# Five norm statistics over two summed chunks instead of three, and the head's matmuls in a new order

## The chip, the cores and the metric

One Trainium2 chip, one core. The metric is the time of one execution on the device in microseconds. The kernel before: median 910.09 us of three timed runs (909.78 to 912.32).

## The reference

One call runs three transformer layers over 256 tokens of width 1024, all in float32. The first layer has a pooling mixer beside attention, a convolutional gated MLP and a gated side input; the second a short convolution beside windowed attention and a SwiGLU; the third gated linear attention beside latent attention and a SwiGLU. What matters for the change are the norms ahead of the large matmuls:

```python
def rms_norm(x, g):
    xf = x.astype(jnp.float32)
    y = xf * lax.rsqrt(jnp.mean(xf * xf, axis=-1, keepdims=True) + EPS)
    return (y * g.astype(jnp.float32)).astype(x.dtype)

h = rms_norm(x, g_mix_pre[i])
proj = h @ w_in[i]          # the first matmul of the kernel, 1024 -> 2048 columns
...
return (xf - mu) * lax.rsqrt(var + LN_EPS) * g + b     # layer_norm, second and third layer
```

The mean over the 1024 features of x*x is the statistic that the change is about. It is formed in five places: for the first norm of the kernel (the head), for the norm ahead of the first layer's MLP, and for three layer norms (ahead of the second layer's MLP, the third layer's input and the third layer's MLP).

## The kernel before, in words

**Layout.** Activations lie feature by feature: a tensor of 256 tokens x 1024 features is 8 chunks of 128 partitions x 256 tokens. `pair(t, i)` is chunks 2i and 2i+1, 512 columns. Weights come as a stream of 284 units of 128 x 1024 floats in the order of their use. SyncE (SP) loads each unit into one of six slots (`raw`), ScalarE (ACT) rounds it to `w_hi`, VectorE (DVE) forms the rest `w_lo` (L1342) and raises `split_done`; TensorE (PE) uses the unit, raises `units_done`, and the slot is free. Activations are split likewise into `hi` and `lo`, and each product is three matmuls: hi x hi, hi x lo, lo x hi (L401 to L403, function `three`).

**The norms.** The matmuls are run on the operand before its division by the root. ACT writes the squares of the eight chunks to `sq` (four ACTIVATEs over a pair each, L1005). DVE sums them in `sum_squares(half)`: half 0 adds pair 1 to pair 0, half 1 adds pair 3 to pair 2 (both L1372, 512 columns) and then chunk 5 to chunk 4 (L1375, 256 columns). After that chunks 0, 1 and 4 hold the whole sum. PE sums over partitions and over these three chunks in `square_mean`, which calls `token_means` (L530): per chunk and half of the tokens one f32 matmul with a single moving column, which the trace shows as two instructions, so twelve in all, each with a weight load of 128 columns. `square_mean` waits for `sq_summed` ahead of chunk 0 and again ahead of chunk 4. DVE then adds eps (`hand_statistic`, L1386), GpSimd (POOL) takes the power -1/2 (L300), PE spreads the result over the partitions (`spread`, L549, four instructions), DVE copies it to `rinv` and multiplies the finished chunks by it when it takes them out of PSUM. Each place has half an output chunk (`out_chunk(..., half=0)`) or a whole one between `square_mean` and `spread`.

**PE's order at a norm.** `first_chunks(o, p, operand)` begins the first two output chunks of the matmul that follows the norm: the matmuls with the high part of the operand first, as ACT delivers it (`norm_hi`), then those with the low part, as DVE delivers it (`operand_ready`). At the head (operand 0) the high matmuls of unit 0 come first, then those of unit 1, each after its own `split_done`, then the low ones of both units, alternating. At the later norms the two units go together throughout.

**The head.** PE's order: `first_chunks` for units 0 and 1, `square_mean(6)`, the table of the attention bias (one f32 matmul over 384 columns, L673), `out_chunk` for unit 2, the spread, then `out_chunk` for units 3, 4 and so on to 11. From unit 4 on each waits for DVE's eviction of the chunk four units back (`evac`), since four chunks share two PSUM banks' places. DVE evicts chunk 0 after copying the table (L1690) and `rinv` (L1693), with L1703. POOL sends the table through DRAM to get `bias`, which attention needs at about 60 us. POOL's first instructions set constants, `mean_w` among them (L310 to L312). Late constants are loaded from ACT's queue after chunk 6; POOL waits for them ahead of L327, PE ahead of the pool matmuls (L693), which come after twelve chunks and two of the four token units.

The order of every engine is written out by hand in the kernel; there is no planner.

Of the kernel before, what the change touches and what calls it, by code (L numbers as in the profile page):

```python
# [11 lines left out]
ALU = mybir.AluOpType  # L12
# [3 lines left out]
P = 128  # L16
SEQ = 256
D = 1024
NCH = D // P
# [11 lines left out]
SLOTS = 6  # L31
# [71 lines left out]
def build(nc, d, out):  # L103
    with ExitStack() as ctx:
# [8 lines left out]
        w_hi = sb("w_hi", [P, SLOTS, UNIT], F32R)  # L113
        w_lo = sb("w_lo", [P, SLOTS, UNIT], F32R)
# [10 lines left out]
        sq = sb("sq", [P, NCH, SEQ])  # L125
# [21 lines left out]
        mean_w = sb("mean_w", [P, 3, P])  # L147
# [55 lines left out]
        S = {n: sem(n) for n in names}  # L203
# [6 lines left out]
        def bank(b, a=0, n=512):  # L210
            return ps[:, b, a:a + n]

        def chunk(b, c):
            return ps[:, b, c * SEQ:c * SEQ + SEQ]
# [5 lines left out]
        def pair(t, i):  # L220

            return t[:, 2 * i:2 * i + 2, :]
# [164 lines left out]
        def _(pe):  # L387
            unit, sq_count, hidden, head_count = Cursor(), Cursor(), Cursor(), Cursor()
# [6 lines left out]
            def given(last):  # L395
                last.then_inc(S["units_done"], 1)
                unit.n += 1
# [6 lines left out]

            def first_chunks(o, p, operand, hi=op_hi, lo=op_lo):

                slots = (unit.n % SLOTS, (unit.n + 1) % SLOTS)

                for part in (((0,), (1,)) if operand == 0 else ((0, 1),)):
                    pe.wait_ge(S["split_done"], unit.at(part[-1] + 1))  # L410
                    for k in range(NCH):
                        if k % 2 == 0:

                            pe.wait_ge(S["norm_hi"], 4 * operand + k // 2 + 1)
                        w = slice(k * P, k * P + P)
                        for i in part:
                            s, dst = slots[i], (o, p)[i]
                            pe.matmul(dst, w_hi[:, s, w], hi[:, k, :], start=k == 0, stop=False)  # L418
                            pe.matmul(dst, w_lo[:, s, w], hi[:, k, :], start=False, stop=False)  # L419
                for k in range(NCH):  # L420
                    if k % 2 == 0:

                        pe.wait_ge(S["operand_ready"], 4 * operand + k // 2 + 1)
                    w = slice(k * P, k * P + P)
                    m = [pe.matmul(dst, w_hi[:, s, w], lo[:, k, :], start=False, stop=k == NCH - 1)  # L425
                         for dst, s in zip((o, p), slots)]
                for last in m:
                    given(last)

            def out_chunk(o, hi=op_hi, lo=op_lo, half=None):  # L430

# [92 lines left out]
            def token_means(b, cols):  # L524

                parts = [(col, w, src) for col, w, chunks in cols for src in chunks]
                for i, (col, w, src) in enumerate(parts):
                    src = src() if callable(src) else src
                    for t in range(2):
                        m = pe.matmul(ps[:, b, col + t:col + t + 1], src[:, t * P:t * P + P], mean_w[:, w, 0:1],  # L530
                                      start=i + t == 0, stop=i + 1 == len(parts), skip_group_check=True)
                m.then_inc(S["stat_done"], 1)

            def square_mean(b):

                def src(c):
                    if c % 4 == 0:
                        sums[0] += 1
                        pe.wait_ge(S["sq_summed"], sums[0])
                    return sq[:, c, :]  # L540
                token_means(b, [(0, 0, [lambda c=c: src(c) for c in (0, 1, 4)])])
            sums = [0]

            def spread(places):

                spreads[0] += 1
                pe.wait_ge(S["tok_rinv_ready"], spreads[0])
                for i, (col, b, at) in enumerate(places):
                    m = pe.matmul(bank(b, at, P), tok_rinv[:, col:col + 1].to_broadcast([P, P]), ident[:],  # L549
                                  start=True, stop=True)  # L550
                m.then_inc(S["spread_done"], 1)
# [110 lines left out]
            for c in range(12):  # L662
                if c >= 4:
                    pe.wait_ge(S["evac"], EV_IN + c - 3)
                if c == 0:
                    first_chunks(chunk(0, 0), chunk(1, 0), 0)
                elif c > 1:
                    out_chunk(chunk(c % 4, 0))
                if c == 0:
                    pe.wait_ge(S["pool_const"], 4)  # L670
                    square_mean(6)
                    pe.wait_ge(S["consts_loaded"], 16 * len(consts))
                    pe.matmul(ps[0:HEADS, 7, 0:384], rel[:], strip, start=True, stop=True  # L673
                              ).then_inc(S["table_ready"], 1)
                if c == 2:
                    spread([(0, 6, SEQ), (1, 6, SEQ + P)])
            def moba_scores(p):
                pair_scores(p, lambda e: proj[e * 64:e * 64 + 64, 4 + p, :], lambda e: proj[e * 64:e * 64 + 64, 8 + p, :])

# [3 lines left out]
            for i in range(4):  # L683
# [4 lines left out]
                if i == 1:  # L688
# [3 lines left out]
                    for g in range(4):  # L692
                        m = pe.matmul(chunk(g // 2, g % 2), wpool[:, g, :], proj[:, g, :], start=True, stop=True)  # L693
# [64 lines left out]
            for t in range(2):  # L758
                m = pe.transpose(bank(6, t * P, P), swa_v[:, t * P:t * P + P], ident[:])
# [74 lines left out]
            for c in range(10):  # L834
# [10 lines left out]
                if c == 3:  # L845
                    for t in range(2):
                        m = pe.matmul(bank(7, t * SEQ, SEQ), proj[0:33, 2, t * P:t * P + P], w_gate[:, 0:256], start=True, stop=True)
# [27 lines left out]
            s = take()  # L875
# [3 lines left out]
            for h in range(MLA_H):  # L879
                for k in range(2):  # L880
                    w = slice(k * 512 + h * P, k * 512 + h * P + P)
                    m = three(chunk(h // 2, h % 2), w_hi[:, s, w], w_lo[:, s, w], op_hi[:, 4 + k, :],
                              op_lo[:, 4 + k, :], k == 0, k == 1)
# [4 lines left out]
            for h in range(GLA_H):  # L888
                a, r = h // 2, h % 2
# [3 lines left out]
                          start=True, stop=False)  # L893
                m = pe.matmul(bank(2 + a, r * SEQ + P, P), v0, cross[:, r, a * P:a * P + P], start=False, stop=True)
# [10 lines left out]
            s = take()  # L905
            for p in range(MLA_H // 2):
                w = slice(p * P, p * P + P)
                three(chunk(4, p), w_hi[:, s, w], w_lo[:, s, w], op_hi[:, 6, :], op_lo[:, 6, :], True, True)
            pe.wait_ge(S["gr_done"], 4)
            for t in range(2):  # L910
                a, b = op_hi[:, 6, t * P:t * P + P], op_lo[:, 6, t * P:t * P + P]
# [417 lines left out]
        def _(dve):  # L1329
# [24 lines left out]
            def chained(ins):  # L1354
                own.done(ins)
                own.settle()
# [10 lines left out]
            def sum_squares(half):  # L1367

                i = 2 * half
                sq_seen[0] += 2  # L1370
                dve.wait_ge(S["sq_ready"], sq_seen[0])
                m = dve.tensor_tensor(pair(sq, i), pair(sq, i), pair(sq, i + 1), ALU.add)  # L1372
                if half:
                    chained(m)
                    m = dve.tensor_tensor(sq[:, 4, :], sq[:, 4, :], sq[:, 5, :], ALU.add)  # L1375
                m.then_inc(S["sq_summed"], 1)
            sq_seen = [0]

            def hand_statistic(b, eps):
# [709 lines left out]
```

## Time and profile before

| | us |
|---|---|
| median of three timed runs | 910.09 (909.78 to 912.32) |
| profiled execution, its own time | 912.03 |
| its span, first to last instruction | 910.2 |
| PE busy | 888.0 (98%) |
| DVE busy | 674.2 (74%) |
| ACT busy | 509.3 (56%) |
| POOL busy | 121.2 (13%) |
| mean granted TensorE clock | 0.996 of full |

The profile is of one execution. Busy times are shares of the span. A matmul's row shows its own duration, which overlaps the next one's; how fast matmuls follow each other is seen from their starts. `PEld` rows are the weight loads, one ahead of each matmul. The time in square brackets at a row's end is the engine's idle time before it and what ended it.

### The profile page before, as it was taken

How to read it: one execution, taken by the hardware profiler on the slowest of the kernel's cores; microseconds unless marked ns; L12 is line 12 of the kernel's file. 1: busy time of each engine (PE TensorE's matmuls, PEld its weight loads, DVE VectorE, ACT ScalarE, POOL GpSimd, SP SyncE). 2: the span in 40 equal slices, each digit the busy share in tenths (PEclk: the TensorE clock that was granted, in tenths of full speed). 3: DMA queues.
4: the chain of work that ended last, by engine and by line, in shares of the span. 5: the costliest groups of instructions: out<-in, count | busy, mean ns of one | idle time of the engine just before them, and what ended most of it. 6: DMA issues, size and time to landing. Idle time of an engine off the chain costs nothing.

```text
span 910.2 us, 18112 instructions
## 1 busy us (share of the span) xinstructions
PE 888.0 (98%) x6748; PEld 840.6 (92%) x6748; DVE 674.2 (74%) x1114; ACT 509.3 (56%) x752; POOL 121.2 (13%) x78
## 2 busy tenths in 40 slices
PE   5999899999999999999999999999999999999997
PEld 5977899999999999989999999999889999999996
DVE  5975797777777866888766686789777887668665
ACT  6355644344334645967555555567387765555552
POOL 1000000000000023001232230300130023324003
PEclk9999999999999999999999999999999999999999
DMA  8863275555564655444655555444334475465531
GB/s 312 325 215 116 70 223 188 190 187 181 185 188 160 189 197 170 140 139 156 196 181 184 185 178 190 149 130 140 116 117 140 139 228 185 165 199 172 181 138 47
DMA packets 44147, 156.82 MB, mean 172 GB/s; under 512 B 5082, under 2 KB 5573, under 8 KB 43973
## 3 DMA queue, kind: packets, MB, share of 16 engines
q1 hardware_dynamic: 42336, 152.17, 51.1%
q10 hardware_dynamic: 1317, 2.43, 0.7%
q0 software_dynamic: 448, 1.59, 0.6%
q8 instruction: 32, 0.52, 0.2%
q14 instruction: 14, 0.11, 0.0%
HBM read 155.11 MB, written 1.06 MB: 172 GB/s over the span
## 4 chain that ended last, share of the span: by engine, by line
PE 91%; DVE 4%; ACT 2%; issue 1%; DMA 1%; SPq 0%; POOL 0%; DVEq 0%; POOLq 0%
PE ps L401 21%; PE ps L402 21%; PE ps L403 21%; PE ps L446 5%; PE ps L448 5%; PE ps L447 5%; PE ps L418 2%; PE ps L425 1%; PE ps L419 1%; PE ps L530 1%; PE ps L506 1%; DVE w_lo L1342 1%; PE ps L507 1%; PE ps L508 1%; PE ps L820 1%
## 5 line engine op out<-in xcount | busy, mean ns | idle before, releaser
L401 PE MATMUL ps<-op_hi,w_hi 128*128 128x258 f32 (+1 forms) x1322 | 375.0, 284 | 1.6 <-DVE op_lo L1495 1.6
L403 PE MATMUL ps<-op_hi,w_lo 128*128 128x258 f32 (+1 forms) x1322 | 372.8, 282 | 0.0
L402 PE MATMUL ps<-op_lo,w_hi 128*128 128x258 f32 (+1 forms) x1322 | 372.4, 282 | 0.0
L1342 DVE TENSOR_TENSOR w_lo<-raw,w_hi 128x1024 fp32r<-128x1024 f32 x224 | 288.3, 1313 | 23.7 <-ACT w_hi L982 21.1
L982 ACT ACTIVATE w_hi<-raw 128x1024 fp32r<-128x1024 f32 x224 | 231.5, 1052 | 71.1 <-PE ps L403 42.4
L401 PEld LDWEIGHTS ps<-op_hi,w_hi 128*128 128x128 f32 x1322 | 249.5, 189 | 5.1 <-ACT bias L1302 2.0
L402 PEld LDWEIGHTS ps<-op_lo,w_hi 128*128 128x128 f32 x1322 | 250.4, 189 | 2.0
L403 PEld LDWEIGHTS ps<-op_hi,w_lo 128*128 128x128 f32 x1322 | 249.4, 189 | 0.0
L977 ACT ACTIVATE w_hi<-raw 128x1024 fp32r<-128x1024 f32 x60 | 63.4, 1057 | 61.7 <-PE ps L403 31.3
L401 PE MATMUL ps<-mix_hi,w_hi 128*128 128x256 f32 x336 | 96.0, 286 | 0.0
L402 PE MATMUL ps<-mix_lo,w_hi 128*128 128x256 f32 x336 | 94.5, 281 | 0.0
L403 PE MATMUL ps<-mix_hi,w_lo 128*128 128x256 f32 x336 | 94.5, 281 | 0.0
L1339 DVE SCALAR_TENSOR_TENSOR w_lo<-raw,row_mean,w_hi 128x1024 fp32r<-128x1024 f32 x60 | 79.3, 1323 | 7.6 <-ACT w_hi L980 5.8
L446 PE MATMUL ps<-w_hi,mix_hi 128*128 128x512 f32 x200 | 80.2, 401 | 0.1
L448 PE MATMUL ps<-w_hi,mix_lo 128*128 128x512 f32 x200 | 79.0, 395 | 0.0
L447 PE MATMUL ps<-w_lo,mix_hi 128*128 128x512 f32 x200 | 78.9, 395 | 0.0
L980 ACT ACTIVATE w_hi<-raw,row_mean 128x1024 fp32r<-128x1024 f32 x60 | 69.2, 1153 | 2.0
L401 PEld LDWEIGHTS ps<-mix_hi,w_hi 128*128 128x128 f32 x336 | 63.2, 188 | 2.0 <-issue 1.7
L402 PEld LDWEIGHTS ps<-mix_lo,w_hi 128*128 128x128 f32 x336 | 63.3, 188 | 0.0
L403 PEld LDWEIGHTS ps<-mix_hi,w_lo 128*128 128x128 f32 x336 | 63.2, 188 | 0.0
L1116 ACT ACTIVATE proj<-proj 128x256 f32<-128x256 f32 x22 | 9.2, 419 | 88.4 <-DVE proj L1618 88.4
L1118 ACT ACTIVATE proj<-proj,shift_col 128x256 f32<-128x256 f32 x44 | 22.5, 511 | 56.3 <-DVE shift_col L1622 56.3
(283 smaller groups left out, 1103.2 us busy)
## 6 DMA issues: line engine op xcount, KB each, us to landing
raw<-in_stream SPq DMA_DIRECT2D x284, 512.0 KB, 3.8
x<-in_x SPq DMA_DIRECT2D x4, 256.0 KB, 5.5
bias<-bias_rows POOLq DMA_DIRECT2D x1, 1024.0 KB, 8.6
work<-in_last_norm SPq DMA_DIRECT2D x1, 1024.0 KB, 5.7
result<-y SPq DMA_DIRECT2D x4, 256.0 KB, 2.0
y<-in_spans ACTq DMA_DIRECT2D x1, 640.0 KB
bias<-bias_rows POOLq DMA_DIRECT2D x1, 512.0 KB, 11.9
proj<-in_gmask ACTq DMA_DIRECT2D x1, 512.0 KB
```

Of the source, the lines that this page charges most:

```text
L401: pe.matmul(o, wh, xh, start=start, stop=False, **kw)
L402: pe.matmul(o, wh, xl, start=False, stop=False, **kw)
L403: return pe.matmul(o, wl, xh, start=False, stop=stop, **kw)
L446: pe.matmul(bank(2 * t + f), a, w_hi[:, s, n], start=first, stop=False, skip_group_check=True)
L447: pe.matmul(bank(2 * t + f), a, w_lo[:, s, n], start=False, stop=False, skip_group_check=True)
L448: m = pe.matmul(bank(2 * t + f), b, w_hi[:, s, n], start=False, stop=last, skip_group_check=True)
L977: own.done(act.activation(w_hi[:, s, :], raw[:, s, :], ACT.Copy, scale=-1.0 / D, accum_out=row_mean[:, s:s + 1]))
L980: m = act.activation(w_hi[:, s, :], raw[:, s, :], ACT.Identity, bias=row_mean[:, s:s + 1])
L982: m = act.activation(w_hi[:, s, :], raw[:, s, :], ACT.Copy)
L1118: m = act.activation(gate[:, c, :], gate_n[:, c, :], ACT.Silu, bias=shift_col[:, c:c + 1])
L1339: m = dve.scalar_tensor_tensor(w_lo[:, s, :], raw[:, s, :], row_mean[:, s:s + 1], fp(w_hi[:, s, :]), ALU.add, ALU.subtract)
L1342: m = dve.tensor_tensor(w_lo[:, s, :], raw[:, s, :], fp(w_hi[:, s, :]), ALU.subtract)
```

## The change

Three edits of the order of PE, one of DVE:

- `first_chunks` for operand 0 runs unit 0 alone, its high and then its low matmuls, and after them unit 1 as a normal `out_chunk`. For the other operands it does what it did.
- The head of PE begins with six f32 matmuls of `mean_w` over 384 columns into PSUM bank 4, whose result nobody reads. They wait for the third constant of POOL.
- `square_mean(6)` and the table of the bias come after unit 2 instead of after unit 1; the spread comes in the middle of unit 3 instead of after unit 2.
- At all five places DVE's last addition takes pair 2 to pair 0 (512 columns) instead of chunk 5 to chunk 4 (256), and `sq_summed` is raised once, after it. `square_mean` waits once and reads chunks 0 and 1: eight instructions instead of twelve.

```diff
             def first_chunks(o, p, operand, hi=op_hi, lo=op_lo):
 
-                slots = (unit.n % SLOTS, (unit.n + 1) % SLOTS)
-
-                for part in (((0,), (1,)) if operand == 0 else ((0, 1),)):
-                    pe.wait_ge(S["split_done"], unit.at(part[-1] + 1))
-                    for k in range(NCH):
-                        if k % 2 == 0:
-
-                            pe.wait_ge(S["norm_hi"], 4 * operand + k // 2 + 1)
-                        w = slice(k * P, k * P + P)
-                        for i in part:
-                            s, dst = slots[i], (o, p)[i]
-                            pe.matmul(dst, w_hi[:, s, w], hi[:, k, :], start=k == 0, stop=False)
-                            pe.matmul(dst, w_lo[:, s, w], hi[:, k, :], start=False, stop=False)
+                together = 1 if operand == 0 else 2
+                outs = ((o, unit.n % SLOTS), (p, (unit.n + 1) % SLOTS))[:together]
+                pe.wait_ge(S["split_done"], unit.at(together))
+                for k in range(NCH):
+                    if k % 2 == 0:
+
+                        pe.wait_ge(S["norm_hi"], 4 * operand + k // 2 + 1)
+                    w = slice(k * P, k * P + P)
+                    for dst, s in outs:
+                        pe.matmul(dst, w_hi[:, s, w], hi[:, k, :], start=k == 0, stop=False)
+                        pe.matmul(dst, w_lo[:, s, w], hi[:, k, :], start=False, stop=False)
...
                     m = [pe.matmul(dst, w_hi[:, s, w], lo[:, k, :], start=False, stop=k == NCH - 1)
-                         for dst, s in zip((o, p), slots)]
+                         for dst, s in outs]
                 for last in m:
                     given(last)
+                if together == 1:
+                    out_chunk(p, hi, lo)
...
             def square_mean(b):
 
-                def src(c):
-                    if c % 4 == 0:
-                        sums[0] += 1
-                        pe.wait_ge(S["sq_summed"], sums[0])
-                    return sq[:, c, :]
-                token_means(b, [(0, 0, [lambda c=c: src(c) for c in (0, 1, 4)])])
+                sums[0] += 1
+                pe.wait_ge(S["sq_summed"], sums[0])
+                token_means(b, [(0, 0, [sq[:, 0, :], sq[:, 1, :]])])
...
                 if c == 0:
+                    pe.wait_ge(S["pool_const"], 3)
+                    for _ in range(6):
+                        pe.matmul(bank(4, 0, 3 * P), mean_w[:, 0, :], mean_w[:].rearrange("p a b -> p (a b)"),
+                                  start=True, stop=True)
                     first_chunks(chunk(0, 0), chunk(1, 0), 0)
+                elif c == 3:
+                    out_chunk(chunk(3, 0), half=0)
+                    spread([(0, 6, SEQ), (1, 6, SEQ + P)])
+                    out_chunk(chunk(3, 0), half=1)
                 elif c > 1:
                     out_chunk(chunk(c % 4, 0))
-                if c == 0:
+                if c == 2:
                     pe.wait_ge(S["pool_const"], 4)
                     square_mean(6)
                     pe.wait_ge(S["consts_loaded"], 16 * len(consts))
                     pe.matmul(ps[0:HEADS, 7, 0:384], rel[:], strip, start=True, stop=True
                               ).then_inc(S["table_ready"], 1)
-                if c == 2:
-                    spread([(0, 6, SEQ), (1, 6, SEQ + P)])
...
-                m = dve.tensor_tensor(pair(sq, i), pair(sq, i), pair(sq, i + 1), ALU.add)
+                own.done(dve.tensor_tensor(pair(sq, i), pair(sq, i), pair(sq, i + 1), ALU.add))
                 if half:
-                    chained(m)
-                    m = dve.tensor_tensor(sq[:, 4, :], sq[:, 4, :], sq[:, 5, :], ALU.add)
-                m.then_inc(S["sq_summed"], 1)
+                    own.settle()
+                    dve.tensor_tensor(pair(sq, 0), pair(sq, 0), pair(sq, 2), ALU.add).then_inc(S["sq_summed"], 1)
```

`own.done(ins)` counts an instruction on DVE's own semaphore, `own.settle()` waits for all counted so far, and `chained(ins)` is both.

## Rows read from the trace of the kernel before

**Rows 1.** The page, busy us (share of the span) xinstructions of PE and PEld.
```profile
PE 888.0 (98%) x6748; PEld 840.6 (92%) x6748; DVE 674.2 (74%) x1114; ACT 509.3 (56%) x752; POOL 121.2 (13%) x78
```

**Rows 2.** Waits of PE, whole span: us in total, times, longest us.
```profile
PE ps L418 <- DVE w_lo L1342: 9.3, 2, 8.7
PE ps L464 <- DVE y L1408: 2.3, 1, 2.3
```

**Rows 3.** Timeline of PE's matmuls, head: start us, us, line, out<-in, [idle before].
```profile
9.76 0.41 PE L418 MATMUL ps<-op_hi,w_hi 128*128 128x256 f32 x1
...
11.90 0.28 PE L418 MATMUL ps<-op_hi,w_hi 128*128 128x256 f32 x1
...
12.86 0.38 PE L418 MATMUL ps<-op_hi,w_hi 128*128 128x256 f32 x1 [0.57 <-DVE w_lo L1342]
...
18.11 0.81 PE L673 MATMUL ps<-work,rel 33*8 33x384 f32 x2
```

**Rows 4.** Timeline of PE's weight loads, head.
```profile
16.67 1.43 PEld L530 LDWEIGHTS ps<-mean_w,sq 128*128 128x128 f32 x12
...
18.84 0.19 PEld L401 LDWEIGHTS ps<-op_hi,w_hi 128*128 128x128 f32 x1 [0.64 <-DVE w_lo L1342]
...
21.68 0.53 PEld L549 LDWEIGHTS ps<-ident,tok_rinv 128*128 128x128 f32 x4
...
24.96 0.19 PEld L401 LDWEIGHTS ps<-op_hi,w_hi 128*128 128x128 f32 x1
```

**Rows 5.** Timeline of POOL, ACT and DVE, head and first stage.
```profile
1.02 0.21 POOL L312 MEMSET mean_w<- 128x128 f32 x1
...
8.60 2.46 DVE L1675 SCALAR_TENSOR_TENSOR op_lo<-x,vec,op_hi 128x256 fp32r<-128x256 f32 x6
...
10.50 1.06 ACT L982 ACTIVATE w_hi<-raw 128x1024 fp32r<-128x1024 f32 x1 [0.40 <-DMA raw<-in_stream]
...
11.59 3.77 DVE L1342 TENSOR_TENSOR w_lo<-raw,w_hi 128x1024 fp32r<-128x1024 f32 x3 [0.53 <-ACT w_hi L982]
...
16.94 0.42 DVE L1375 TENSOR_TENSOR sq<-sq 128x256 f32<-128x256 f32 x1
...
18.65 0.72 POOL L300 TENSOR_TENSOR tok_rinv<-tok_var,minus_half 128x2 f32<-128x2 f32 x1 [17.12 <-DVE tok_var L1386]
...
22.89 0.42 DVE L1703 TENSOR_TENSOR work<-ps,rinv 128x256 f32<-128x256 f32 x1
...
49.21 1.35 POOL L327 CAST gmask<-proj 128x1024 uint8<-128x1024 f32 x1 [23.39 <-DMA w_gate<-in_w_gate]
```

**Rows 6.** Groups by line (busy us, mean ns), then timelines, at the later norms.
```profile
L1372 DVE TENSOR_TENSOR sq<-sq 128x512 f32<-128x512 f32 x10 | 6.5, 683 | 0.3 <-ACT sq L1005 0.3
...
105.03 0.43 DVE L1375 TENSOR_TENSOR sq<-sq 128x256 f32<-128x256 f32 x1
105.53 1.42 PEld L530 LDWEIGHTS ps<-mean_w,sq 128*128 128x128 f32 x12
...
411.69 0.43 DVE L1375 TENSOR_TENSOR sq<-sq 128x256 f32<-128x256 f32 x1
412.28 1.43 PEld L530 LDWEIGHTS ps<-mean_w,sq 128*128 128x128 f32 x12
...
603.53 0.43 DVE L1375 TENSOR_TENSOR sq<-sq 128x256 f32<-128x256 f32 x1
604.89 1.43 PEld L530 LDWEIGHTS ps<-mean_w,sq 128*128 128x128 f32 x12
...
715.63 0.42 DVE L1375 TENSOR_TENSOR sq<-sq 128x256 f32<-128x256 f32 x1
715.98 1.42 PEld L530 LDWEIGHTS ps<-mean_w,sq 128*128 128x128 f32 x12
```

**Rows 7.** Windows: us, busy PE PEld DVE ACT POOL, granted clock, DMA share, GB/s.
```profile
97.30:100.50 3.20, 3.20 (x16) 2.90 (x15) 3.18 (x8) 2.27 (x6) 0.00 (x0) 0.50 0.00 0
...
677.50:680.90 3.40, 1.82 (x10) 1.25 (x9) 3.23 (x6) 2.08 (x4) 0.00 (x0) 1.00 0.47 154
```

More of the change, by code:

```diff
@@ L527, in token_means @@
                 for i, (col, w, src) in enumerate(parts):
-                    src = src() if callable(src) else src
                     for t in range(2):
```

## Prediction

> **What bounds the kernel.** I read the engine shares first: PE is busy for 98% of the span [rows 1]. Then the waits of PE over the whole span, where the reader is to see how little there is to win: two waits of the head's `first_chunks` sum to 9.3 us, 8.7 of it ahead of the first matmul, and the next longest wait anywhere is 2.3 us, ahead of the transposes at 96 us [rows 2]. So the end moves by what PE is spared and by little else. Third, the timeline of the head, engine by engine [rows 3 to 5], and last the four later norms [rows 6].
>
> In the head PE begins at 8.7 us on unit 0. The starts at 9.76 and 11.90 are ten matmuls apart, 0.214 us each, so 256 columns pass at the lower level, 1.2 GHz. The one at 11.90 takes 0.28 instead of 0.41: the clock is then at the upper level. The sixteen matmuls of unit 0 are followed by a wait of 0.57 us until 12.86 [rows 3]. What ends it is the chain of unit 1: its DMA lands at 10.50, ACT makes `w_hi`, DVE's first `w_lo` from 11.59 ends some 1.25 us later (three take 3.77) [rows 5]. No part of this chain is edited, so 12.86 stays the earliest start of unit 1. From there PE runs without a gap: 32 matmuls until 16.67, twelve statistic instructions until 18.11, the table until 18.84, 24 matmuls until 21.68, then the spread and 24 more until 24.96 [rows 3, 4].
>
> **The head, step by step.** 24 matmuls take 21.68 - 18.84 = 2.84 us, 0.118 each [rows 4]. The twelve statistic instructions (three chunks, two halves, each f32 matmul in two passes) take 18.11 - 16.67 = 1.44, or 0.12 each [rows 3, 4]. The spread takes 24.96 - 21.68 - 2.84 = 0.44. The table takes 18.84 - 18.11 = 0.73.
>
> Unit 0 alone first. If PE's clock is up at 8.74, its 16 high matmuls end at 8.74 + 16 x 0.118 = 10.63. The eight low ones need `op_lo`, whose last three pairs DVE finishes at 8.60 + 2.46 = 11.06; the last pair is used no sooner than 10.63 + 6 x 0.118 = 11.34, so nothing waits and unit 0 is over at 11.57. Then PE waits for 12.86. New times: unit 1 until 15.70, unit 2 until 18.54 (its `w_lo`, the second of the three, is there at 14.1). The statistic has eight instructions, 0.96, until 19.50. DVE's last addition starts at 16.94 [rows 5] and ends at about 17.6, long before. The table goes until 20.23, half of unit 3 until 21.65, the spread until 22.09, the other half until 23.51. Before it was 24.96: **1.45 us less**. It is eight low matmuls of unit 0 (0.95), now done inside PE's wait for unit 1, and four statistic instructions (0.48).
>
> What could be late next? POOL's root came at 18.65 + 0.72 = 19.37, 1.26 after the statistic's end [rows 4, 5]; now that is 20.76, and the spread starts at 21.65. Unit 4 needs the eviction of chunk 0: it ended at 22.89 + 0.42 = 23.31, 1.63 after the spread's start [rows 4, 5]; now 21.65 + 1.63 = 23.28, and unit 4 starts at 23.51. That leaves 0.2. Table copy and bias transfer go out some 1.4 later. SP's stream transfers hang on `split_done`, and DVE's fifth split is pushed by the longer addition, 0.27 at most; it is for unit 4, 4 us away. The late constants land at 49.2 [rows 5] while PE's pool matmuls, their first user, stand in the same stage after twelve chunks and two units, at least 24.96 + 8 x 2.84 + 2 x 2.84 = 53.4 by the row durations. Over 4 us of cover, 2.7 after the change. I take the head's gain whole.
>
> **The warm-up.** The constants it reads are set at 1.02 + 0.21 = 1.23 [rows 5], and PE waits for nothing else. The nearest row is the table's f32 matmul over 384 columns: two passes in 0.73, so 0.65 to 0.73 for one at the upper level and twice that at the lower. Six take 7.8 to 8.8 us if all run low. The clock rose 3.2 us after the first matmul in the head (8.7 to 11.9 [rows 3]). With such a rise at about 4.5, 3.2 us of low work leave 4.6 to 5.6, run in half the time: over at 6.8 to 7.3. Bounds for the delay to unit 0: none, or, if all six run low, 1.23 + 8.8 - 8.74 = 1.3 us, of which PE's 1.29 us wait before unit 1 takes all. So the warm-up costs nothing in either case, and against this profiled execution it also gives nothing: there the clock was up at 11.9, before 12.86, the moment from which a low clock would count. An execution of before in which the clock rises later pays half of what lies beyond 12.86. Bounds: 0 and half of the 3.8 us of work up to 16.67, 1.9. I take 0 against the profile and 0.3 against the median, near the row.
>
> The Trainium skill (TensorE: Matmul & The Clock Gate, Part 1) says that the array is slow by default, that activity frees the clock, and that the moment varies from run to run. One execution can't show that; by it the median of before holds a cost that its profile doesn't, which is why I do not put this term at zero.
>
> **The four later norms.** Each loses four statistic instructions, 0.48 by the head, 0.45 by these rows' own spacing (twelve loads take 1.43 with the last one's 0.19 in it, so 1.24 / 11 = 0.113). I take 0.45. But DVE's last addition grows from 256 to 512 columns, 0.43 to 0.69 (ten such additions over 512 columns took 0.683 each [rows 6]), and PE now needs it at once, where it needed it only for the last four instructions before. PE follows DVE by 0.05 (12.86 against 12.81). Norm at 105: addition until 105.72, PE from 105.77 instead of 105.53, so 0.24 is given back and 0.21 stays. At 411: until 412.38, 412.43 against 412.28, 0.30 stays. At 603: done at 604.22, PE arrives at 604.89, all 0.45 stays. At 715: 716.32, 716.37 against 715.98, 0.06 stays [rows 6]. Together **1.02 us less**. The statistic's way over DVE and POOL to the spread moves with its end, and half a unit still covers it.
>
> **Sum.** 1.45 + 1.02 = 2.47. The profiled execution took 912.03 around its span of 910.2, so it would become 909.6. The median before is 910.09, 1.9 lower than that profiled execution, and the three timed runs spread over 2.5 us, about one or two half-clock stretches: the trace has such a one of 3.2 us at clock 0.50 after the 2.3 us wait [rows 2, 7], worth up to 1.6. From the median: 910.09 - 2.47 - 0.3 = **907.3**. What this kernel's measurement can tell from no change is about 0.3%, 2.7 us, so the forecast lies on that line.
>
> **Rivals.**
> Clock gain larger: the median of before pays for a late rise in the head, up to 1.9, and the change removes it in each run. For it: the spread of the timed runs. Against: the profile shows none. 910.09 - 2.47 - 1.6 = 906.0, chance 0.2.
>
> Head gain absorbed: the 0.2 of cover over the eviction of chunk 0 is too thin, or a transfer becomes late, and PE waits at unit 4. Only the norms remain: 910.09 - 1.02 = 909.1. Against it: the splits and the constants have microseconds. Chance 0.12.
>
> The clock falls in the gap between warm-up and unit 0 (some 1.5 to 2 us). Unit 0 then runs its 16 high matmuls at 0.213, until 12.15, and the low ones until 13.1, so unit 1 starts 0.24 late: 907.9. Against it: a stretch in which PE was idle nearly half the time kept clock 1.00; for it: the stretch after the 2.3 us wait fell to 0.50 [rows 7]. Chance 0.13. The same page of the Trainium skill (the table "Why this matters for your kernels") warns of idle gaps between bursts that bring the slow clock back; by that rule the time would be this 907.9, and this trace agrees at one wait and not at another.
>
> Slower: the warm-up doesn't start at 1.2. Its six matmuls stand ahead of unit 0 in PE's order and take some 5.5 us (3.2 low, 2.3 high); unit 0 takes 2.83 more. If they begin after 12.86 - 5.5 - 2.83 = 4.5, every later microsecond is lost, and from 4.5 + 2.5 = 7.0 the kernel is slower than before. Begun at 8.7 it would be 910.09 - 2.5 + 4.2 = 911.8. For it only that the trace shows no work on PE before 8.7; against it, that nothing but the constants is waited for. Chance 0.03.
>
> The forecast has 0.52. Range for 8 in 10: 905.4 to 909.8, which takes in the clock's bound below and the absorbed head above. The line of faster by over 0.3% is 907.36: 0.33 of the forecast's 0.52, all of the clock's 0.2 and 0.03 of the falling clock's 0.13 lie below it, 0.56 in all. Slower by over 0.3% (912.8) is the slow warm-up with its full price and what I haven't thought of, 0.03. Within is the rest, 0.41.
>
> **What would show it.** In the profile after: six f32 matmuls over at about 7; unit 0 at 0.118 each from 8.74 and over at 11.6; a wait of some 1.3 us until 12.86; unit 4 at 23.5; PE's wait for the last addition of 0.2, 0.15, none and 0.4 us at the four later norms. The forecast is wrong if unit 1 starts later than 13.1, if PE waits ahead of unit 4, or if a later stage shows a wait grown by over a microsecond.

## The result, and the profile after

The changed kernel takes 909.17 us in the median of 22 runs (908.23 to 910.97) against 911.68 (909.78 to 912.95) for the kernel before in as many runs beside it. The ratio is 0.9978, 95% interval 0.9971 to 0.9984: 2.0 us less, 1.5 to 2.6. (The two medians lie 2.5 apart: the 22 executions of the kernel before fall into ten of 909.8 to 910.9 and twelve of 911.4 to 913.0, and their median stands at the edge of the second group.) A second timing of the same kernel gave 0.9982 (0.9973 to 0.9990). The forecast was 907.3, 2.8 us less, with the greater chance on a gain of over 0.3%. The kernel got faster, by less than that. Of the 1.9 us between 907.3 and 909.17, 1.6 are the base: the three runs that the forecast started from had a median of 910.09, the 22 have 911.68. The profiled execution took 909.27 around a span of 907.5, 2.76 less than the one before.

Waits of PE after, whole span (us in total, times, longest us), against [rows 2]:

```profile
PE ps L464 <- DVE y L1409: 2.3, 1, 2.3
PE ps L401 <- DVE op_lo L1496: 1.6, 1, 1.6
PE ps L664 <- POOL minus_half L313: 1.3, 1, 1.3
PE ps L529 <- DVE sq L1377: 0.9, 2, 0.7
PE ps L401 <- DVE w_lo L1344: 0.9, 1, 0.9
PE ps L416 <- DVE y L1482: 0.9, 1, 0.9
PE ps L416 <- DVE w_lo L1344: 0.9, 1, 0.9
```

The 8.7 us ahead of the first matmul have become 1.3 ahead of the warm-up (L664) and 0.9 between it and unit 0. The line to notice is the fourth: L529 is the statistic, L1377 DVE's last addition. Before, the list has no such wait.

Timeline of PE, DVE and PE's weight loads in the head after (start us, us, ...), against [rows 3 to 5]:

```profile
1.27 6.56 PE L664 MATMUL ps<-mean_w 128*128 128x384 f32 x12 [1.27 <-POOL minus_half L313]
8.69 0.39 PE L416 MATMUL ps<-op_hi,w_hi 128*128 128x256 f32 x1 [0.86 <-DVE w_lo L1344]
...
10.84 1.11 PE L423 MATMUL ps<-op_lo,w_hi 128*128 128x256 f32 x8
12.87 0.39 PE L401 MATMUL ps<-op_hi,w_hi 128*128 128x256 f32 x1 [0.92 <-DVE w_lo L1344]
...
18.67 0.95 PE L529 MATMUL ps<-mean_w,sq 128*128 128x1 f32 x8
19.55 0.81 PE L677 MATMUL ps<-work,rel 33*8 33x384 f32 x2
...
21.70 0.53 PEld L545 LDWEIGHTS ps<-ident,tok_rinv 128*128 128x128 f32 x4
...
22.92 0.42 DVE L1704 TENSOR_TENSOR work<-ps,rinv 128x256 f32<-128x256 f32 x1
```

Unit 0 is over by 11.95 and PE waits for unit 1, which starts at 12.87 as before. The eviction of chunk 0 ends at 23.34. Unit 4's first weight load starts at 23.58 where it was 24.96 [rows 4], and the lead stays until the transposes, which begin at 95.01 after and at 96.41 before: 1.40.

The statistic at the norms 2, 3, 4 and 5 after, against [rows 6]:

```profile
104.36 0.69 DVE L1377 TENSOR_TENSOR sq<-sq 128x512 f32<-128x512 f32 x1
105.20 1.02 PE L529 MATMUL ps<-mean_w,sq 128*128 128x1 f32 x8 [0.71 <-DVE sq L1377]
...
410.83 0.69 DVE L1377 TENSOR_TENSOR sq<-sq 128x512 f32<-128x512 f32 x1
411.67 1.02 PE L529 MATMUL ps<-mean_w,sq 128*128 128x1 f32 x8
...
602.50 0.69 DVE L1377 TENSOR_TENSOR sq<-sq 128x512 f32<-128x512 f32 x1
604.01 0.95 PE L529 MATMUL ps<-mean_w,sq 128*128 128x1 f32 x8
...
712.63 0.69 DVE L1377 TENSOR_TENSOR sq<-sq 128x512 f32<-128x512 f32 x1
713.47 1.02 PE L529 MATMUL ps<-mean_w,sq 128*128 128x1 f32 x8 [0.22 <-DVE sq L1377]
```

At norm 2 PE is kept 0.71 us, where 0.2 was forecast; at norm 5 0.22 instead of 0.4; at norm 4 it isn't kept at all, as forecast, and at norm 3 the row shows no wait where 0.15 was forecast.

And the clock. Windows of the kernel after (us, busy PE, PEld, DVE, ACT, POOL, granted clock, DMA share, GB/s), against [rows 7]:

```profile
91.50:94.90 3.40, 1.17 (x6) 0.60 (x4) 1.69 (x5) 2.47 (x7) 1.11 (x2) 1.00 0.88 261
95.00:98.30 3.30, 3.29 (x16) 3.27 (x16) 2.28 (x6) 0.80 (x2) 0.00 (x0) 0.50 0.09 36
98.40:101.70 3.30, 3.30 (x28) 3.18 (x27) 3.30 (x9) 3.30 (x9) 0.00 (x0) 1.00 0.02 5
```

The clock is at half from 95.0 to 98.3, so all sixteen transposes run slow and the matmuls after them fast. Before it was at half from 97.3 to 100.5 [rows 7], half a transposing and half a matmul stretch. The profile before had a second half-clock stretch, which the one after has not (the same window before, then after):

```profile
643.40:646.70 3.30, 3.30 (x10) 2.45 (x8) 2.13 (x4) 0.00 (x0) 1.40 (x1) 0.50 0.63 195
...
643.40:646.70 3.30, 3.30 (x34) 2.82 (x33) 2.20 (x5) 0.40 (x1) 1.39 (x1) 1.00 0.57 178
```

Between the statistics of norms 4 and 5 the profile before has 111.09 us (606.26 to 717.35) and the one after 109.53. So 1.5 of the 2.76 us between the two profiled executions are luck of the clock (e1_head and the changed kernel, both without a fall there, take 109.56 and 109.53), and a comparison of these two alone would have confirmed the forecast for a wrong reason.

### The profile page after: what moved, and what is told of

Its sections match the earlier page's. It is cut to its first block, busy times and chain, and to the rows that moved or that the text cites. A ratio compares the mean times of both kernels' runs of the same rounds, so it can differ in the third digit from the quotient of the medians.

```text
span 907.5 us, 18095 instructions
## 1 busy us (share of the span) xinstructions
PE 890.6 (98%) x6740; PEld 840.1 (93%) x6740; DVE 675.6 (74%) x1114; ACT 509.2 (56%) x752; POOL 120.8 (13%) x78
## 4 chain that ended last, share of the span: by engine, by line
PE 90%; DVE 5%; ACT 2%; issue 1%; DMA 1%; SPq 0%; POOL 0%; DVEq 0%; POOLq 0%
PE ps L401 21%; PE ps L403 21%; PE ps L402 21%; PE ps L446 5%; PE ps L448 5%; PE ps L447 5%; DVE w_lo L1344 1%; PE ps L506 1%; PE ps L416 1%; PE ps L529 1%; PE ps L423 1%; PE ps L417 1%; PE ps L508 1%; PE ps L507 1%; PE ps L822 1%
## 5 line engine op out<-in xcount | busy, mean ns | idle before, releaser
L357 POOL TENSOR_SCALAR x<-sq,vec 128x256 f32<-128x256 f32 x16 | 41.0, 2563 | 97.0 <-DVE mix_lo L1635 97.0
```

The costliest lines, as they stand in the source:

```text
L357: pool.tensor_scalar(x[:, c, :], sq[:, c, :], vcol(gain, layer * 8 + c), vcol(shift, layer * 8 + c), ALU.mult, ALU.add).then_inc(S["x_norm ...
```

## The experiments

Each was timed beside the kernel before, by the same ratio; 0.1% is 0.9 us. In the text below, a full-clock execution is a timed one whose mean granted clock was 0.999 or more (the half clock ahead of its first rise isn't in that figure). The kernel before had 43 of them in 94, with a mean of 910.15 us; the changed kernel 7 in 33, with 908.51, so 1.6 less. A place in a profile is compared by stretches, as "from the first transpose to the first matmul after norm 2's statistic".

**The changed kernel again (a0_after).**

> The changed kernel itself, on the same chip as its parts. Its first timing gave a ratio of 0.9978 to before, 2.0 us. Theory A (the parts by their rows, with a clock that falls or not at the transposes near 96 us): 2.0 to 2.5 us below before. Theory B (the clock explains most of it): the difference moves with the runs by a microsecond or more.

0.9982 (0.9973 to 0.9990), 1.6 us. Its profile has no half clock near 95 us, which makes it the one to measure norm 2 by.

**The head alone (e1_head)**: the changed kernel with `sum_squares` and `square_mean` as before.

```diff
-                    dve.tensor_tensor(pair(sq, 0), pair(sq, 0), pair(sq, 2), ALU.add).then_inc(S["sq_summed"], 1)
+                    m = dve.tensor_tensor(sq[:, 4, :], sq[:, 4, :], sq[:, 5, :], ALU.add)
+                m.then_inc(S["sq_summed"], 1)
...
-                token_means(b, [(0, 0, [sq[:, 0, :], sq[:, 1, :]])])
+                token_means(b, [(0, 0, [lambda c=c: src(c) for c in (0, 1, 4)])])
```

> Head in the new order and warmed up, but the statistics over three chunks as before. Theory A: eight low matmuls of unit 0 go into the wait for unit 1, 0.95 us below before, and nothing at the later norms. Theory B (the warm-up's clock is the main part): 1.5 to 2 us below before. Theory C (the head's gain is absorbed later): no difference.

0.9987 (0.9978 to 0.9996), 1.2 us. In its profile the transposes begin at 95.60, 0.81 earlier than in the profile before. Unit 1 started at 12.99 there and at 12.86 before, which the change doesn't touch; counted from unit 1's start it is 82.61 against 83.55, so 0.94 earlier, theory A's 0.95 (timeline of PE in e1_head):

```profile
12.99 0.38 PE L401 MATMUL ps<-op_hi,w_hi 128*128 128x256 f32 x1 [0.94 <-DVE w_lo L1348]
...
95.60 1.97 PE L464 MATMUL ps<-ident,y 128*128 128x128 f32 x16 [2.34 <-DVE y L1414]
```

The head's gain isn't absorbed: theory C falls. Its five full-clock executions have a mean of 908.95, 1.2 less than those of before. The 0.3 beyond the profile's 0.94 agree with the early rise of the clock in before's own profile (below), but lie inside the interval.

**The statistics alone (e2_stats)**: the kernel before with the new `sum_squares` and `square_mean`, the head in its old order.

> Only the statistics over two chunks; the head in its old order. There PE reaches the statistic at 16.67 and DVE's longer last addition ends at 17.63, so PE waits 1.0 us and saves 0.48: the head loses 0.5. The later norms save 0.2, 0.3, 0.45 and 0.06 by the prediction, less if PE arrives there earlier relative to DVE. Theory A: 0.1 to 0.5 us below before. Theory B (statistics do nothing): 0.5 above.

1.0027 (1.0017 to 1.0037), 2.5 us slower. Both theories missed the size. PE does wait for the addition in the head (0.85), and then this happens (timeline of PE, then windows):

```profile
17.53 1.02 PE L529 MATMUL ps<-mean_w,sq 128*128 128x1 f32 x8 [0.85 <-DVE sq L1371]
18.48 0.87 PE L669 MATMUL ps<-work,rel 33*8 33x384 f32 x2
19.29 0.58 PE L401 MATMUL ps<-op_hi,w_hi 128*128 128x256 f32 x1
```
```profile
15.80:19.10 3.30, 2.45 (x18) 1.74 (x16) 2.68 (x4) 3.30 (x5) 0.27 (x1) 1.00 1.03 410
19.20:22.50 3.30, 3.30 (x16) 3.22 (x16) 0.55 (x1) 0.52 (x1) 1.13 (x2) 0.50 0.62 209
```

After a wait, eight instructions with one moving column and the small table, the clock is at half in the second window, and from unit 2's first matmul to the spread it takes 4.4 us instead of 2.9. The half-clock stretch is from one profile; but of the ten timed executions none had a mean clock above 0.998, where 16 of the 33 of before beside it had 0.999 or more. Of the new kernel's two parts one alone makes it slower; only the new order of the head, which puts unit 2 ahead of the statistic, lets the longer addition be hidden and the statistic stand between full units.

**Without the warm-up (e3_cold)**: the changed kernel without the six matmuls.

```diff
-                    pe.wait_ge(S["pool_const"], 3)
-                    for _ in range(6):
-                        pe.matmul(bank(4, 0, 3 * P), mean_w[:, 0, :], mean_w[:].rearrange("p a b -> p (a b)"),
-                                  start=True, stop=True)
```

> The changed kernel without the six warm-up matmuls. Theory A (a cold unit 0 fits nearly into the wait for unit 1): unit 1 starts at 13.1 instead of 12.86, 0.2 to 0.5 us slower than the changed kernel when the clock rises by 12. Theory B (the clock rises late in many executions and the warm-up removes that): 0.6 to 1.5 us slower than the changed kernel, and more spread.

1.0009 (1.0001 to 1.0018): slower than before, and 2.5 us slower than the changed kernel timed beside it, more than either theory allowed. A second profile of the same kernel (e3_look) was taken to see where.

> A second profile of the changed kernel without the warm-up. Theory A (a unit 0 at half clock, its low matmuls included, pushes unit 1): unit 1 starts between 13.1 and 14.4 us. Theory B: unit 1 at 12.9 and the loss elsewhere.

Timeline of PE in the second profile:

```profile
12.48 1.91 PE L423 MATMUL ps<-op_lo,w_hi 128*128 128x256 f32 x8
14.19 0.41 PE L401 MATMUL ps<-op_hi,w_hi 128*128 128x256 f32 x1
```

In both profiles unit 1 starts 1.3 late (14.13 and 14.19): with unit 0 alone in front, its low matmuls too run at half clock, which rose at 13.95 and 14.5. Theory A of e3_look holds. These 1.3 us are half of the loss; the clock was at half near 96 us in both, which the other half may be, but two profiles don't settle that.

**The later norms alone (e5_later)**: the kernel before, two chunks at norms 2 to 5.

```diff
                     chained(m)
-                    m = dve.tensor_tensor(sq[:, 4, :], sq[:, 4, :], sq[:, 5, :], ALU.add)
+                    if sq_seen[0] == 4:
+                        m = dve.tensor_tensor(sq[:, 4, :], sq[:, 4, :], sq[:, 5, :], ALU.add)
+                    else:
+                        m = dve.tensor_tensor(pair(sq, 0), pair(sq, 0), pair(sq, 2), ALU.add)
...
-                token_means(b, [(0, 0, [lambda c=c: src(c) for c in (0, 1, 4)])])
+                token_means(b, [(0, 0, [lambda c=c: src(c) for c in ((0, 1, 4) if three_chunks else (0, 1))])])
```

> The kernel before with the two-chunk statistic at the four later norms only; the head untouched. The prediction's fourth part says 1.02 us below before. Theory A (from the profiles of the parts: norm 2 loses 0.36, since PE gets there 0.5 to 0.7 ahead of DVE's longer addition; norms 3 and 4 save 0.24 and 0.38; norm 5 nothing): 0.3 us below before. Theory B (the statistic hardly matters, the clock decides): no difference.

0.9995 (0.9985 to 1.0004), 0.5 us less with zero inside. The interval, from 1.4 less to 0.4 more, holds theory A's 0.3, the prediction's 1.02 and theory B's nothing alike, so the ratio decides nothing here. The full-clock executions say more: the five of this kernel took 909.76 to 910.01, mean 909.91, the fifteen of before beside them had a mean of 910.19. That is 0.3 less, and not 1.02. The profile shows why: at norm 2 PE waits 0.55 for the addition (L1382), and from the first transpose (96.44) to the first matmul after the statistic (106.71) it took 10.27, the stretch that the table below compares.

**Three chunks again at norm 2 only (e10_norm2)**, in the changed kernel.

```diff
+                    if 4 < sq_seen[0] <= 8:
+                        m = dve.tensor_tensor(sq[:, 4, :], sq[:, 4, :], sq[:, 5, :], ALU.add)
+                    else:
+                        m = dve.tensor_tensor(pair(sq, 0), pair(sq, 0), pair(sq, 2), ALU.add)
...
-                token_means(b, [(0, 0, [sq[:, 0, :], sq[:, 1, :]])])
+                token_means(b, [(0, 0, [lambda c=c: src(c) for c in ((0, 1, 4) if three_chunks else (0, 1))])])
```

> The changed kernel with three chunks again at norm 2 (the one at 105 us) alone. Theory A (PE gets there 0.5 to 0.7 ahead of DVE's longer addition, so that two chunks cost 0.36 more than three): PE's wait at that statistic is gone, transposes to the end of the statistic in 9.9 us where the clock doesn't fall, instead of 10.26; 0.3 to 0.5 us below the changed kernel. Theory B (the prediction's arithmetic, which has 0.2 saved there): 0.2 us above it.

0.9979 (0.9968 to 0.9990), from which neither sign against the changed kernel can be told. Its two full-clock executions took 908.05 and 908.17, 0.4 below the changed kernel's 908.51, theory A's sign and size; two are few. In its profile PE's wait ahead of norm 2's statistic is gone. The stretch has a half clock in it there, so the 9.9 forecast for a full one has to be read from other kernels; the table below does that.

**The last addition in two pieces (e6_split)**, each with its own signal, PE waiting for one chunk at a time (PE's part of the edit is left out here).

```diff
-                    dve.tensor_tensor(pair(sq, 0), pair(sq, 0), pair(sq, 2), ALU.add).then_inc(S["sq_summed"], 1)
+                    for c in range(2):
+                        dve.tensor_tensor(sq[:, c, :], sq[:, c, :], sq[:, 4 + c, :], ALU.add).then_inc(S["sq_summed"], 1)
```

> The changed kernel with DVE's last addition cut in two of 256 columns, each with its own signal, so that PE starts on chunk 0 while DVE adds chunk 1. Theory A (PE waits for DVE's last addition at norms 2, 3 and 5): its wait shrinks by 0.27 at norms 2 and 5 and by 0.15 at norm 3, 0.6 to 0.7 us below the changed kernel. Theory B (the wait is on something else): no difference.

0.9971 (0.9960 to 0.9982), 2.6 us below before and about 1 below the changed kernel, which was timed at another time. Timeline at norm 5:

```profile
710.71 1.28 DVE L1377 TENSOR_TENSOR sq<-sq 128x512 f32<-128x512 f32 x2
712.03 0.76 DVE L1381 TENSOR_TENSOR sq<-sq 128x256 f32<-128x256 f32 x2
...
712.60 1.02 PE L530 MATMUL ps<-mean_w,sq 128*128 128x1 f32 x8
```

PE starts 0.57 after the first piece's start, while DVE is on the second, and of PE's waits for `sq` one of 0.2 is left, at norm 2. From norm 4's statistic to norm 5's it took 109.29 against 109.53, from norm 2's to norm 3's 306.32 against 306.47: 0.24 and 0.15, the 0.27 and 0.15 expected. From norm 3's to norm 4's it is 192.08 against 192.27, another 0.2 that neither theory expected. PE's wait is on the addition, theory A.

**Idle matmuls in the wait ahead of the transposes (e4_fill)**, three f32 matmuls like those of the warm-up, in the changed kernel.

```diff
             row_filler(7, 8)
+            for _ in range(3):
+                pe.matmul(bank(4, 0, 3 * P), mean_w[:, 0, :], mean_w[:].rearrange("p a b -> p (a b)"),
+                          start=True, stop=True)
             turn_rows(0)
```

> The changed kernel with three idle f32 matmuls over 384 columns (some 2.0 us) in PE's 2.3 us wait ahead of the transposes at 95 us. Theory A (that wait is what lets the clock fall there, and a fall costs 0.8 us through the transposes and DVE): no half-clock stretch at 94 to 101 us, median 0.3 to 0.5 us below the changed kernel, the transposes over in 1.7 us. Theory B (the clock falls in spite of it, or the matmuls delay the transposes): no gain, or 0.3 us slower.

0.9982 (0.9973 to 0.9991), the same as a0_after. Timeline of PE and windows:

```profile
92.46 2.10 PE L721 MATMUL ps<-mean_w 128*128 128x384 f32 x6
94.97 1.97 PE L464 MATMUL ps<-ident,y 128*128 128x128 f32 x16 [0.41 <-DVE y L1412]
```
```profile
91.50:94.90 3.40, 3.06 (x11) 1.71 (x9) 1.73 (x5) 2.47 (x7) 1.11 (x2) 1.00 0.81 283
95.00:98.30 3.30, 2.39 (x20) 2.18 (x21) 2.99 (x8) 1.50 (x4) 0.00 (x0) 1.00 0.03 11
```

The transposes aren't delayed and run at the full clock. The two kernels with the filling have no half clock there in their profiles; of the fifteen profiles without it ten have one between 94 and 102 us. That agrees with theory A on the cause but doesn't show it: five of fifteen have none without any filling, so two such profiles would come by chance in one case of nine. The gain of 0.3 to 0.5 us that theory A had did not show.

**Both of these (e8_both).**

> The changed kernel with DVE's last addition in two pieces and with the three idle matmuls ahead of the transposes at 95 us. Theory A (the two act at different places): the split's 0.6 to 0.9 us, and the stretch at half clock near 95 us gone, 2.7 to 3.3 us below before, fewest executions with a clock under 0.998. Theory B (as for the idle matmuls alone, the transposes' clock is hidden behind DVE): the same as the split alone, 0.997 of before.

0.9964 (0.9952 to 0.9977), median 907.87, 3.3 us below before: the lowest ratio of this study, though the split alone has the lower median (907.79). The intervals of the two overlap, so the filling's own share isn't shown. The split's is: the five full-clock executions have a mean of 907.71, the five of e4_fill, which differs by the split alone, 908.49, so 0.8 less. At norm 2 the stretch of the table below takes 10.01 here, between three chunks (9.90) and two (10.26).

**The warm-up alone, in the old order (e9_warm)**, and three further profiles of it (e9_look, e9_look2, e9_look3).

> The kernel before with the six warm-up matmuls and nothing else. By the prediction's sum 0 against its profile and 0.3 below its median. Theory A (the clock's rise comes anywhere between 11.9 and 15 us and what lies beyond 12.86 costs half): 0.3 to 0.5 us below before. Theory B (the wait of 2.0 us for unit 1 that a warm unit 0 leaves, then the light statistic, let the clock fall again): up to 1.5 us slower than before.

> A second profile of the kernel before with the warm-up alone, whose twelve times were nearly all 2 to 4 us above before's best. Theory A (a warm unit 0 ends at 11 and PE waits 1.7 us for unit 1, so that with the statistic's and the table's light work the clock falls in the head): a half-clock stretch between 12 and 22 us. Theory B (the falls at 97 and 643 us of its first profile are the whole of it): the head at full clock and both of these again.

> A third profile of the kernel before with the warm-up alone. The first two had the head at full clock. Theory A (the clock falls in the head in most executions): a half-clock stretch between 12 and 22 us and a time near 912 to 914. Theory B (it doesn't, and the falls near 97 and 643 are all): the head at full clock again.

> A fourth profile of the same kernel, with the same two expectations: theory A, a half-clock stretch between 12 and 22 us; theory B, the head at full clock.

1.0022 (1.0012 to 1.0032): 2.0 us slower than before, the opposite of theory A. The three executions of the further profiles took 910.53, 909.98 and 912.25. All four profiles have the head at full clock and in time: PE waits 1.5 to 1.7 us for unit 1, unit 2 starts at 18.75 to 18.95, and three of the four have half clock near 97 us, two also near 643. So the fall in the head that theory B names was never caught. The loss goes with the clock all the same: eleven of the twelve timed executions had a mean clock of 0.996 or less, against 8 of the 31 of before beside them, and the one full-clock execution took 909.95, 0.2 less than before's 910.19. Five had 0.994 and took 913.5 to 914.5, where the profile with two such stretches has 0.996 and 912.83, so something more than the seen ones happened in them. Where, stays open.

**The kernel before once more (b_look).**

> A second profile of the kernel before. Theory A (the moment of the clock's rise differs from one execution to the next): the rise not at 11.9 but up to 15, unit 2 up to 1 us later than 18.84. Theory B: the rise at 11.9 again.

Timeline of PE:

```profile
13.02 0.58 PE L418 MATMUL ps<-op_hi,w_hi 128*128 128x256 f32 x1
...
14.89 0.41 PE L418 MATMUL ps<-op_hi,w_hi 128*128 128x256 f32 x1
...
15.32 0.29 PE L418 MATMUL ps<-op_hi,w_hi 128*128 128x256 f32 x1
...
17.95 1.39 PE L530 MATMUL ps<-mean_w,sq 128*128 128x1 f32 x12
19.27 0.81 PE L673 MATMUL ps<-work,rel 33*8 33x384 f32 x2
```

The clock rises at 15.3 here, at 11.9 in [rows 3]; the table comes at 19.27 instead of 18.11, 1.16 us late, of which 0.16 are unit 1's later start (13.02 for 12.86). With the same cold head it rose at 12.3 in e2_stats and at 13.3 in e5_later. Theory A holds.

## Why the prediction was right or wrong, point by point

The terms, measured in profiles. Each stretch runs from an instruction to the same one further on, and only stretches without a half clock, or with it in the same place, are compared.

```
stretch                          three chunks            two chunks                 change
start to the first transpose     96.41 before            95.01 after                -1.40
transposes to norm 2, full clock 9.90 e1, 9.91 e9_look2  10.26 a0, e2; 10.27 e4, e5  +0.36
  the same, all transposes slow  10.58 b_look, e9_look   11.07 after, e3, e3_look   +0.49
norm 2 to norm 3                 306.76 before, .75 e1   306.47 after, .53 a0       -0.26
norm 3 to norm 4                 192.60 before, .63 e1   192.27 after, .19 a0       -0.39
norm 4 to norm 5, full clock     109.56 e1               109.53 after, .58 e4        0.0
norm 5 to PE's last matmul       186.88 before, e1       187.11 after, .13 a0       +0.24
```

The sum is 1.45 us less, at the lower end of the measured 1.5 to 2.6; the full-clock executions have 1.6 less. What is left, 0.2 to 0.5, agrees with the clock's rise in the head, which costs before 0 to 1.0 us and the changed kernel nothing, but it is a remainder and was not measured by itself.

- **What bounds the kernel, and unit 1's start at 12.86.** Right: 12.87 after, ended by the same `w_lo`. The closeness is luck: where nothing of PE's held it up, unit 1 started anywhere from 12.57 (e5_later) to 13.34 (e8_both), and all behind it in the head moves along.
- **The head, 1.45.** Right, 1.40, and so it is in every profile when counted from unit 1's start: 83.54 to 83.57 us to the transposes in the order of before with an early clock, 82.13 to 82.17 in the changed one with its warm-up. Its parts too: the eight low matmuls 0.94 for 0.95 by e1_head (82.61), the statistic 0.99 instead of 1.44. The forecast 0.2 us of cover over chunk 0's eviction held: it ended at 23.34, and unit 4 shows no wait. The rival of an absorbed head is refuted by a gap of 1.40 that still stands at 95 us.
- **The warm-up.** Six matmuls ended at 7.8, not at 6.8 to 7.3, since the clock rose later than the 4.5 assumed (at 6.19); it had no consequence. The head's gain rests on it: without it (e3_cold) unit 1 starts 1.3 late and the kernel is slower than before. Unit 0 ran at full clock, so the falling clock in the gap and the late start, the slower rival, did not come. That it gives nothing against the profile before and something against other executions was right, and so was the reason: the rise does vary (11.9, 12.3, 13.3, 15.3), the last costing 1.0 us. The Trainium skill's statement (TensorE: Matmul & The Clock Gate, Part 1) that its moment varies from run to run agrees with these four rows. The rival of a clock gain of 1.6 was too large; 0.2 to 0.5 is what is left for it. But e9_warm, the warm-up in the old order, came out 2.0 us slower, which no rival had.
- **Norm 2, the step that failed.** Forecast 0.21 less, measured 0.36 more (0.49 where the transposes run slow). I took PE's arrival 0.5 after the start of DVE's last addition from the two rows 105.03 and 105.53 [rows 6] as a property of the kernel. It was one of that execution: its clock was at half from 97.3 to 100.5 [rows 7], which slowed the first six or so of PE's matmuls after the transposes and hardly DVE (its last addition started 8.62 after the first transpose, and 8.55 where the clock was full). With a full clock PE is 0.6 earlier. Timelines of DVE and PE in e1_head, three chunks:

```profile
95.60 1.97 PE L464 MATMUL ps<-ident,y 128*128 128x128 f32 x16 [2.34 <-DVE y L1414]
...
104.15 0.42 DVE L1381 TENSOR_TENSOR sq<-sq 128x256 f32<-128x256 f32 x1
104.24 1.39 PE L530 MATMUL ps<-mean_w,sq 128*128 128x1 f32 x12
```

  and in a0_after, two:

```profile
95.09 1.97 PE L464 MATMUL ps<-ident,y 128*128 128x128 f32 x16 [2.34 <-DVE y L1409]
...
103.63 0.69 DVE L1377 TENSOR_TENSOR sq<-sq 128x512 f32<-128x512 f32 x1
104.47 1.02 PE L529 MATMUL ps<-mean_w,sq 128*128 128x1 f32 x8 [0.55 <-DVE sq L1377]
```

  DVE's last addition starts 8.55 and 8.54 after the first transpose; the statistic 8.64 and 9.38. So it is put off by 0.74 and shortened by 0.38 (1.26 to the next matmul, then 0.88): 0.36 lost. The sum had it put off by 0.24 and shortened by 0.45. I had the row that shows the half clock among my rows, and used it for the median only. None of the three signs by which the forecast was to be wrong appeared; what showed the error was a smaller one, this wait of 0.71 for 0.2.
- **Norms 3 to 5.** Right in sign and kind: 0.26, 0.39 and nothing for 0.30, 0.45 and 0.06. One cause of what is missing is common to them: four statistic instructions are worth 0.38, not 0.45. With norm 2 the four norms give 0.29 less where the sum had 1.02.
- **Not foreseen.** After norm 5 the changed kernel takes 0.24 longer to PE's last matmul. e1_head and e2_stats, each with one half of the change, have 186.88 and 186.89, while e5_later, whose instructions there are the same as e2_stats's, has 187.13. No wait of PE accounts for it: in e5_later against e9_look2 it grows by 0.04 us about every 25.7 us, from 740 us on. Whether it comes from where the program's instructions lie is a guess; no run tests it, and it is open.
- **The sum.** 2.8 forecast, 2.0 measured. Against the forecast's terms norm 2 lost 0.57, the stretch after norm 5 0.24, and the head and the other norms 0.2 together; the remainder put down to the clock may have given back up to 0.2 over the 0.3 that was taken. The rest of the distance from 907.3 to 909.17 is the median of three runs as a base. The greater chance went to a gain over 0.3%, and it was 0.22%, with an interval (0.16 to 0.29%) that leaves 0.3 out.

## What to carry to other kernels

Where an engine is to wait for another after a change, the distance between their arrivals is the whole price, and it has to be read from an execution whose clock was full on the way there, or bounded by what half a stretch at the lower clock does to one of the two and not to the other. An addition that must be complete before its reader starts is better given in pieces of the reader's size, if this kernel is a guide: the same work in two halves with two signals was worth 0.8 us over the four later norms. And edits that each look like a saving can depend on one another: the shorter statistic alone made this kernel 2.5 us slower, the warm-up alone 2.0 slower, and the new kernel without its warm-up 0.8 slower than before; all together made it 2.0 faster.

## What the runs showed of the hardware that I had not expected

The granted clock fell to half in one profile after a stretch in which PE was never idle for long but had only light work: after a wait of 0.85, eight one-column matmuls and a 33-row table (e2_stats, at 19.1 us). A wait of 2.3 us between dense stretches was followed by a half clock in ten of fifteen profiles, and by none in the two in which idle matmuls filled 2.1 us of it. The Trainium skill (TensorE: Matmul & The Clock Gate, the table "Why this matters for your kernels") warns of idle gaps of PE between bursts of matmuls as what brings the slow clock back. The ten profiles with a fall near the 2.3 us wait agree, the five without one show that such a wait doesn't always do it, and e2_stats has its fall after a wait of no more than 0.85 us. And a warm-up that is harmless in one order goes with 2 us more in another (e9_warm), although four profiles show no loss where the warm-up acts.
